# A two-layer transformer block on one core: x given with its channels on the partitions as well, and the first norm taken from that copy

## What was changed

x is given to the kernel a second time as `x_t`, with channels on the partitions. `x_t` takes the place of `h` in the first loads, and lies in the storage of `v`. ACT and DVE write `xt_h` and `xt_l` from it directly, so the transposes of x on PE and their PSUM banks go. The squares are taken of `x_t` by ACT, four instructions of two blocks each, into the storage of `nat`; DVE sums them over the blocks, six and then two of them, in two reductions that read with a stride of 256 elements; PE sums over the partitions with four float32 matmuls of one column against a column of ones; and DVE's `rsqrt` reads the two columns from PSUM. These matmuls stand behind the twelve of chunk 3 and ahead of the table's matmul, which stood ahead of chunk 3. Chunk 0 comes in two transfers, the first with its own semaphore. `h` is loaded by SP in one transfer of 1 MB behind chunk 11. PE's matmuls on zeros are eight in a row instead of four and three around a transpose. The gains are loaded ahead of the identity matrix.

```
+        def laid_scalar(act, pair):
+            act.wait_ge(x_in[pair], 16)
+            for k in (2 * pair, 2 * pair + 1):
+                last = nc.scalar.activation(xt_h[:, k], x_t[:, k], ACT.Copy, scale=gain[:, k:k + 1])
+            last.then_inc(xt_hi, 1)
+        def laid_vector(dve, pair):
+            dve.wait_ge(x_in[pair], 16)
+            dve.wait_ge(xt_hi, pair + 1)
+            for k in (2 * pair, 2 * pair + 1):
+                last = nc.vector.scalar_tensor_tensor(
+                    out=xt_l[:, k], in0=x_t[:, k], scalar=gain[:, k:k + 1],
+                    in1=xt_h[:, k].bitcast(F32), op0=ALU.mult, op1=ALU.subtract)
+            last.then_inc(xt_lo, 1)
+        def x_squares_scalar(act):
+            for pair in range(4):
+                nc.scalar.activation(x_sq[:, 2 * pair:2 * pair + 2], x_t[:, 2 * pair:2 * pair + 2], ACT.Square,
+                                     scale=D ** -0.5).then_inc(ms_ready, 1)
+        def x_root_vector(dve):
+            for part, (first, end) in enumerate(((0, 6), (6, 8))):
+                dve.wait_ge(ms_ready, end // 2)
+                nc.vector.tensor_reduce(score[:, part], x_sq[:, first:end].rearrange("p k s -> p s k"),
+                                        AX.X, ALU.add).then_inc(x_root, 1)
+            dve.wait_ge(x_root, 3)
+            rsqrt(dve, ms[:, 0:2], rs[:, 0:2], 1.0, EPS, 2, source=x_means).then_inc(rs_ready, 1)
+        def x_mean_tensor(pe):
+            pe.wait_ge(x_root, 2)
+            for t in range(NT):
+                for part in range(2):
+                    last = nc.tensor.matmul(x_means[:, t:t + 1], score[:, part, t * P:(t + 1) * P], one[:, 0:1],
+                                            start=part == 0, stop=part == 1)
+            last.then_inc(x_root, 1)
...
                 if c == 3:
-                    tables.tensor(pe)
                     take_chunk(pe, n)
...
                     used(last, n)
+                    x_mean_tensor(pe)
+                    tables.tensor(pe)
                     return
...
-                    if k < 3:
-                        norm_tensor(pe, self.name, (k + 1) // 2, ((k + 1) % 2,))
...
-                rms_scalar(act, self.name)
+                if self.name == "ffn1":
+                    x_squares_scalar(act)
...
-                root_vector(dve, self.name)
+                if self.name == "ffn1":
+                    x_root_vector(dve)
...
                 for c in range(4):
-                    load_chunk(sp, n + c)
+                    if self.name != "ffn1" or c:
+                        load_chunk(sp, n + c)
                     if self.name == "ffn1" and c < 3:
-                        cols = slice((c + 1) * S, (c + 2) * S)
-                        sp.dma_start(h[:, :, cols], dram["x"][:, :, cols]).then_inc(x_in[c + 1], 16)
+                        ks = slice(2 * c + 2, 2 * c + 4)
+                        sp.dma_start(x_t[:, ks], dram["x_t"][:, ks]).then_inc(x_in[c + 1], 16)
                 for c in range(4, 4 * self.steps + 4):
                     load_chunk(sp, n + c)
+                    if self.name == "ffn1" and c == 11:
+                        sp.dma_start(h[:], dram["x"]).then_inc(x_in[0], 16)
...
-            sp.dma_start(h[:, :, 0:S], dram["x"][:, :, 0:S]).then_inc(x_in[0], 16)
+            sp.dma_start(x_t[:, 0:2], dram["x_t"][:, 0:2]).then_inc(x_in[0], 16)
+            for tile, landed in ((0, first_tile_in), (1, w_loaded[0])):
+                cols = slice(tile * TW, (tile + 1) * TW)
+                sp.dma_start(w_raw[:, 0, cols], dram["ffn1_first"][0][:, cols]).then_inc(landed, 16)
...
             pe.wait_ge(blanks, 1)
-            wake(4)
+            wake(8)
             pe.wait_ge(ident_in, 16)
-            norm_tensor(pe, "ffn1", 0, (0,))
-            wake(3)
```

More of the change, by code:

```diff
@@ L258, in build @@
         v = sb("v", [P, NT, D])
+        x_t = v.rearrange("p t (a s) -> p (t a) s", s=S)
         pet = sb("pet", [P, 6, S])
@@ L263, in build @@
         nat = sb("nat", [P, 2, NT, TW])
+        x_sq = nat.rearrange("p b t (a s) -> p (b t a) s", s=S)
         lg = sb("lg", [P, 2, TW])
@@ L295, in build @@
         x_in = [sem(f"x_in{part}") for part in range(4)]
+        first_tile_in = sem("first_tile_in")
+        x_root = sem("x_root")
         tile_hi = sem("tile_hi")
@@ L382, in first_hi @@
         def first_hi(act, n):
-            act.wait_ge(w_loaded[n], 16)
             for tile, full in ((0, tile_hi), (1, w_hi)):
+                if n == 0 and tile == 0:
+                    act.wait_ge(first_tile_in, 16)
+                else:
+                    act.wait_ge(w_loaded[n], 16)
                 cols = slice(tile * TW, (tile + 1) * TW)
@@ L444, in source_ready @@
                 eng.wait_ge(mem_in, 16)
-            elif name == "ffn1":
-                for landed in x_in:
-                    eng.wait_ge(landed, 16)
             else:
@@ L455, in norm_tensor @@
             for pair, bank in [(2 * half + p, norm_banks(name)[2 * half + p]) for p in pairs]:
-                if name == "ffn1":
-                    pe.wait_ge(x_in[pair], 16)
-                elif pair % 2 == 0:
+                if pair % 2 == 0:
                     source_ready(pe, name, pair // 2)
@@ L471, in pair_scalar @@
         def pair_scalar(act, name, pair):
-            k0, to, bank = 4 * NORM[name], xt_h, norm_banks(name)[pair]
+            k0, to, bank = 4 * (NORM[name] - 1), xt_h, norm_banks(name)[pair]
             act.wait_ge(xt_ps, k0 + pair + 1)
@@ L492, in root_vector, with rsqrt @@
             c = 2 * NORM[name]
-            dve.wait_ge(ms_ready, RMS_AT[name])
+            dve.wait_ge(ms_ready, RMS_AT[name] + 3)
             rsqrt(dve, ms[:, c:c + 2], rs[:, c:c + 2], 1.0, EPS, 2).then_inc(rs_ready, 1)
-        def rsqrt(dve, x, y, scale, eps, n, parts=None):
+        def rsqrt(dve, x, y, scale, eps, n, parts=None, source=None):
             a = newton[:, 0:n]
@@ L503, in rsqrt @@
             else:
-                own(dve, dve_own, nc.vector.tensor_scalar(x, x, scale, eps, ALU.mult, ALU.add))
+                own(dve, dve_own, nc.vector.tensor_scalar(x, x if source is None else source, scale, eps,
+                                                          ALU.mult, ALU.add))
             own(dve, dve_own, nc.vector.tensor_scalar(a.bitcast(I32), x.bitcast(I32), 1, None,
@@ L853, in scalar @@
                     next_hi(act, self.n0)
-                rms_scalar(act, self.name)
+                if self.name == "ffn1":
+                    x_squares_scalar(act)
+                else:
+                    rms_scalar(act, self.name)
                 if self.gated:
@@ L963, in vector @@
                 chunks = [self.n0 + 4 * self.steps + c for c in range(4)]
+                if self.name == "ffn1":
+                    dve.wait_ge(x_in[0], 2 * 16)
                 if self.gated:
@@ L3053, in _ @@
         def _(act):
+            act.dma_start(gain[:], dram["gains"]).then_inc(consts_in, 16)
             act.dma_start(const[:, C_ID:C_ID + P], dram["consts"][:, C_ID:C_ID + P]).then_inc(ident_in, 16)
-            act.dma_start(gain[:], dram["gains"]).then_inc(consts_in, 16)
             nc.scalar.preload_act_table(ACT.Silu)
@@ L3059, in _ @@
             for part in range(3):
-                pair_scalar(act, "ffn1", part)
+                laid_scalar(act, part)
                 first_hi(act, part)
-            pair_scalar(act, "ffn1", 3)
+            laid_scalar(act, 3)
             split_hi(act, 3)
@@ L3075, in _ @@
             for part in range(3):
-                pair_vector(dve, "ffn1", part)
+                laid_vector(dve, part)
                 first_lo(dve, part)
-            pair_vector(dve, "ffn1", 3)
+            laid_vector(dve, 3)
             split_lo(dve, 3)
```

10 lines of the change are left out of this document (7 added, 3 removed).

## The computation

```
def rmsnorm(x, g):
    xf = x.astype(jnp.float32)
    y = xf * lax.rsqrt(jnp.mean(xf * xf, axis=-1, keepdims=True) + EPS)
    return (y * g.astype(jnp.float32)).astype(x.dtype)

def swiglu(x, w_gu, w_down):
    gate, up = jnp.split(x @ w_gu, 2, axis=-1)
    return (jax.nn.silu(gate) * up) @ w_down
...
        h = h + 0.5 * swiglu(rmsnorm(h, ffn1_norm[l]), ffn1_w_gu[l], ffn1_w_down[l])
```

## Where the time went without the edit

| | |
|---|---|
| median of three runs | 1266.13 us |
| the profiled execution, first to last instruction | 1264.6 us |
| PE busy | 1254.7 us, 99% |
| DVE busy, ACT busy | 763.8 us, 652.4 us |
| moved by DMA | 221.74 MB, 175 GB/s on average |

### Its profile

How to read it: one execution, slowest core, us unless ns; L and a number is a source line. 1 busy time by engine, 2 the same in 40 slices (tenths; PEclk the granted TensorE clock), 3 DMA queues, 4 the chain that set the end, 5 groups by cost and what they waited for, 6 DMA issues and landing times.

```text
span 1264.6 us, 17026 instructions
## 1 busy us (share of the span) xinstructions
PE 1254.7 (99%) x6856; PEld 1087.0 (86%) x6856; DVE 763.8 (60%) x1084; ACT 652.4 (52%) x844; POOL 16.9 (1%) x21
## 2 busy tenths in 40 slices
PE   9999999999999999999999999999999999999998
PEld 7888888888888888889988899999888888999896
DVE  6555448888675654547875675454553656754554
ACT  6454437465455454446864563443555755643443
POOL 0000000001000000000000000000000000000001
PEclk9999999999999999999999999999999999999999
DMA  8855545654533655545643265553565332665530
GB/s 297 290 179 195 187 149 206 224 183 135 183 131 128 233 191 184 190 134 175 215 152 117 84 248 190 195 188 131 182 233 185 115 107 93 230 217 176 195 134 34
DMA packets 39486, 221.74 MB, mean 175 GB/s; under 512 B 4501, under 2 KB 5669, under 8 KB 23920
## 3 DMA queue, kind: packets, MB, share of 16 engines
q1 hardware_dynamic: 36800, 213.94, 49.4%
q0 software_dynamic: 1024, 4.22, 1.1%
q10 hardware_dynamic: 1584, 2.48, 0.7%
HBM read 219.56 MB, written 1.07 MB: 174 GB/s over the span
## 4 chain that ended last, share of the span: by engine, by line
PE 96%; ACT 2%; DVE 1%; issue 1%; ACTq 0%; DVEq 0%
PE ps L429 23%; PE ps L431 23%; PE ps L430 23%; PE ps L672 5%; PE ps L671 5%; PE ps L670 5%; PE ps L1728 2%; PE ps L1750 2%; PE ps L463 1%; PE ps L1737 1%; PE ps L708 1%; PE ps L1117 1%; ACT whi L371 1%; PE ps L2461 1%; PE ps L2463 1%; PE ps L2462 1%
## 5 line engine op out<-in xcount | busy, mean ns | idle before, releaser
L379 DVE TENSOR_TENSOR wlo<-w_raw,whi 128x2048 fp32r<-128x2048 f32 (+3 forms) x238 | 458.6, 1933 | 373.9 <-ACT whi L371 373.7
L371 ACT ACTIVATE whi<-w_raw 128x2048 fp32r<-128x2048 f32 (+4 forms) x242 | 390.8, 1622 | 404.1 <-PE ps L431 302.9
L429 PE MATMUL ps<-whi,xt_h 128*128 128x512 f32 (+3 forms) x740 | 291.0, 393 | 0.6 <-DVE wlo L403 0.2
L431 PE MATMUL ps<-whi,xt_l 128*128 128x512 f32 (+3 forms) x740 | 285.2, 385 | 0.0
L430 PE MATMUL ps<-wlo,xt_h 128*128 128x512 f32 (+3 forms) x740 | 284.6, 385 | 0.0
L429 PE MATMUL ps<-whi,ot_h 128*128 128x512 f32 x570 | 225.2, 395 | 0.0
L431 PE MATMUL ps<-whi,ot_l 128*128 128x512 f32 x570 | 222.3, 390 | 0.0
L430 PE MATMUL ps<-wlo,ot_h 128*128 128x512 f32 x570 | 222.1, 390 | 0.0
L429 PEld LDWEIGHTS ps<-whi,xt_h 128*128 128x128 f32 x740 | 139.0, 188 | 29.9 <-issue 3.9
L431 PEld LDWEIGHTS ps<-whi,xt_l 128*128 128x128 f32 x740 | 138.9, 188 | 27.7
L430 PEld LDWEIGHTS ps<-wlo,xt_h 128*128 128x128 f32 x740 | 139.1, 188 | 25.9
(11 more groups left out here) (264 smaller groups left out, 1055.2 us busy)
## 6 DMA issues: line engine op xcount, KB each, us to landing
w_raw<-ffn_mid SPq DMA_DIRECT2D x80, 768.0 KB, 4.3
w_raw<-mlp_mid SPq DMA_DIRECT2D x56, 1024.0 KB, 5.0
w_raw<-w_qkv SPq DMA_DIRECT2D x12, 1024.0 KB, 5.4
w_raw<-w_sb_qkv SPq DMA_DIRECT2D x12, 1024.0 KB, 5.0
w_raw<-w_xkv SPq DMA_DIRECT2D x8, 1024.0 KB, 5.0
w_raw<-ffn_first SPq DMA_DIRECT2D x8, 512.0 KB, 4.2
w_raw<-w_gate_b SPq DMA_DIRECT2D x4, 1024.0 KB, 5.0
w_raw<-w_gate_a SPq DMA_DIRECT2D x4, 1024.0 KB, 5.1
```

The costliest lines, as they stand in the source:

```text
L371: nc.scalar.activation(whi[:, s, 0:tiles * width], w_raw[:, s, 0:tiles * width], ACT.Copy).then_inc(w_hi, 1)
L379: nc.vector.tensor_tensor(wlo[:, s, 0:tiles * width], w_raw[:, s, 0:tiles * width], whi[:, s, 0:tiles * width].bitcast(F32), ALU.subtract) ...
L429: nc.tensor.matmul(acc, hi, whi[:, s, c], start=start, stop=False)
L431: return nc.tensor.matmul(acc, lo, whi[:, s, c], start=False, stop=stop)
```

## Expected

PE bounds the kernel, so only its stream's start counts: chunk 3 done at 18.9, x_mean 1.0, `rsqrt` 2.37, then 2.37 gives 24.64 instead of 22.27. That adds 2.4 to 1266.13: 1268.5 us, range 1266.8 to 1271.7.

## On the chip

The edit hardly moved the run time (+0.37%).

The changed kernel takes 1270.77 us (median of 5 runs, 1270.08 to 1271.62), the kernel before 1266.27 (5 runs, 1265.6 to 1266.35): a ratio of 1.0037, 95% interval 1.0027 to 1.0048, so 4.5 us slower. The profiled execution itself took 1271.62 us and has a span of 1269.7, 5.1 us more than before.

A forecast was written before the change was run, and what follows sets the result against it.

The forecast's parts named there:

- The likeliest single case: Stream starts at 24.64 instead of 22.27 us because the root comes later: +2.4 us, 1268.5 us; chance 0.45.
- (a): PE's clock falls in the gap before the stream, costing 3.1 us: 1271.6 us; chance 0.17.
- (b): DVE's strided reductions take twice as long, or x_mean takes 2 us: 1269.5 to 1270.0 us; chance 0.15.
- Only the start of the stream counts: PE is unbroken from 22.27 us on; whatever moves that first matmul moves the end by as much.
- Start of PE's work, 7.8 us: After the matmuls on zeros, PE begins real work at about 7.8 us, as before.
- rival (c): Clock rises earlier during the zeros, so x_mean starts 1.0 us earlier: 1267.5 us; chance 0.17.
- The sum that ends last: PE's sum over partitions waits for PE's queue until 18.9 us, with DVE's reductions done at 17.9.
- x_mean 1.0 us, the root 2.37 us, from there to the stream 2.37 us: After chunk 3: PE's sum ready at 19.9 us, DVE's `rsqrt` done at 22.27, stream starting at 24.64.
- Landing of chunk 3: Chunk 3's DMA lands at 12.7 us, issued some 0.6 us later, and sets when its `whi` is ready (13.8).
- rival (d): Clock rises earlier and DMAs run at 429 GB/s, chunk 3 landing at 10.9: 1265.7 us; chance 0.06.
- Gains and identity "needed later than they land": At the first loads, swapping the order of gains and identity costs nothing, as both land before they are needed.
- h behind chunk 11: The 1 MB transfer takes 2.8 to 3.6 us of DMA; chunk 12 still lands by 42.9, in time.

The follow-up runs named there:

- the version with five fillers: Changed kernel with DVE additions replacing reductions, PE's sum inside chunk 3, five unused matmuls in PE's gap, one `wlo` piece earlier: 1267.54 us, 1.0010 to before.
- fillers twice: Changed kernel plus twelve unused 512-column matmuls on PE behind the table's matmul, measured in two rounds: 1269.74 us, then 1270.16 us.
- contiguous reductions: Changed kernel plus twelve unused PE matmuls, squares laid out token by token so DVE's reductions read contiguously: 1270.54 us, 1.0033 to before.
- root late: Kernel before, plus 2.9 us of unused DVE products between ACT's squares and the root: 1269.91 us, 1.0031 to before.
- no fillers: Changed kernel with DVE additions replacing the strided reductions and PE's sum between chunk 3's halves, without unused PE matmuls: 1268.64 us, 1.0017 to before.

## Review

### Why the prediction was right, and where it was not

The direction and the range held: 1270.77 in 1266.8 to 1271.7, and slower was the likeliest of the three. The likeliest single case, +2.4 us, was not what happened: it was 2.7 us of later root, as forecast but for 0.3, and on the median 1.8 us of clock, which the forecast left out. The range held with luck. Its upper end came from the clock's fall alone (a); the fall and the slow reductions (b) came together, which no term of the range had, and the sum still fitted because (b) cost 0.3 us instead of the 1.0 to 1.5 put down for it. Step by step:

- **Only the start of the stream counts.** Right. The five microseconds of the profiled execution are all there at 30.84 us; the version with five fillers has its stream 1.06 us late and its time 1.2 us late.
- **Start of PE's work, 7.8 us.** It was 7.10; in the kernel before the row says 7.61, so "as before" was 0.2 us off. The clock rose earlier (rival (c)): the sixteen records of matmuls on zeros took 6.07 us and not 16 x 0.42 = 6.7, and 5.55 in the second profile of the changed kernel. PE was through with chunk 3 at 18.2 instead of 18.9. It won nothing, since PE was not what came last.
- **The sum that ends last.** This is the step that failed. I had it wait for PE's queue (18.9, with the reductions done at 17.9). It waited for DVE, to 19.1, because the strided reduction of 1536 elements took 2.96 us and not 1.75: rival (b), whose price of twice the row was met to 1.7 times for this one and not at all for the smaller. The order that I had described came back as soon as the stride was gone.
- **x_mean 1.0 us, the root 2.37 us, from there to the stream 2.37 us.** Measured 1.05; 20.25 to 22.61, 2.36; and 2.22 from 22.61 to the end of L412 at 24.83, the same 2.22 as before (19.90 to 22.12). So the later root was 2.7 us where I had 2.4. The error of the step above is that small because the reductions end at 19.1, only 0.2 us behind the 18.9 at which I had PE.
- **The clock.** This term failed too. It was left out of the forecast, with 0.17 as rival (a) at 3.1 us; it came in all ten runs of the changed kernel by their averaged clocks, and cost 2.3 and 1.8 us in its two profiles. The trace of before could not show it, since PE has no such gap there. The argument against (a), that the gap "isn't empty", did not help: a wait of 2.9 us was left in it. The Trainium skill says ("TensorE: Matmul & The Clock Gate", "HAM oscillation — how this bites in real kernels") that idle stretches between bursts bring the half rate. The changed kernel's traces agree (0.50 from 24 to 26 us, behind 2.9 us of waiting); the profiled execution with 2.85 us behind full work does not.
- **Landing of chunk 3.** ACT took it at 12.89 (forecast 12.7). Its issue came at 4.80, 0.6 us earlier than before and not 0.6 later. The DMAs did run nearly at rival (d)'s rate from 5 to 12.9 us (405 GB/s, before 377), but at 117 instead of 166 GB/s in the first 5 us, and the two cancel. ACT's own queue came free at the same moment (12.88): it is busy without a gap from 8.97 us on, and in the profiles of five versions it takes chunk 3 just 3.9 us after chunk 1. So the landing alone did not set this time, as the forecast has it, and that the number came out is partly luck.
- **Gains and identity "needed later than they land".** Wrong: ACT waited 2.58 us for the gains, to 5.53, a microsecond later than the 4.4 of before, though they were issued first. It cost nothing in the changed kernel as far as PE goes, which waited 0.76 us for the reductions later on. What it moved on ACT's side no run shows.
- **h behind chunk 11.** Right: ACT's wait for chunk 12 is still one for PE, 2.23 us.

```profile
44.31 1.49 ACT L377 ACTIVATE whi<-w_raw 128x1536 fp32r<-128x1536 f32 x1 [2.23 <-PE ps L440]
```

What stays open: why the stride costs nothing with two elements a token and 1.2 us with six, and what decides whether one and the same gap brings the fall in an execution.

### What to carry to other kernels

A step that hung on one engine (squares with a running sum on ACT) and now crosses three (ACT, DVE, PE, and back to DVE) is paid in waits, even where each piece is cheaper and every engine has time. Here the copy of x could save 1.8 us at most, and the root's detour cost all of it and 2.7 us more, before the clock. Where PE is the bound, price the gap that a change opens twice: once for its length, and once for the matmuls behind it, which may run at half the clock (1.0 to 2.3 us here). One profile is not enough to judge such a loss: look whether the runs make groups, and at each run's averaged clock. And when you fill such a gap, let the fillers end before the real work is due.

### What the runs showed of the hardware that I had not expected

- DVE's reduction of 1536 elements: 1.75 us contiguous, 2.96 us with a 1 KB stride; of 512 elements, two a token, 0.68 us both ways. ACT writing 512 elements with a 32-byte stride: 1.24 us against 0.55.
- DVE's elementwise instructions are slower while GpSimd's run beside them: 3.22 us for two `wlo` tiles instead of 1.28 in the same execution. ACT's did not slow (1.15 us for two tiles both ways).
- The clock's fall comes in part of the executions of one and the same kernel. Five sets of runs (fillers twice, contiguous reductions, root late, no fillers) make two groups some 1.0 to 1.4 us apart, and the averaged clock of each run tells which group it is in. Six of the other kernels lie within 0.3 to 0.9 us in 10 or 11 runs each. Three profiles of an upper run show the fall itself (fillers again, contiguous reductions, no fillers).
- PE's clock fell behind a gap of 1.4 us after the table's matmul in 7 of 11 runs, behind 2.85 us after full work in 3 of 7, and behind 1.39 us after full work in none of 11. Five matmuls of 512 columns in the first of these gaps kept it up in all 11.
